# Delta-rule decay and beta rows: eight transposed broadcast columns per tile in place of a ones-matmul over masked rows

## The chip, the cores and the metric

The kernel runs on one core of one Trainium2 chip, in float32. The metric is the device time of one execution in microseconds (us). A group of runs is told by its median. One further execution was taken with the hardware profiler, and all rows below are from that one.

## The reference, cut to what matters

The program is one inference step of a two-layer decoder trunk with 512 prompt tokens and 64 sample tokens (8 sequences of 8). Layer 0 mixes tokens with a gated delta rule over 8 heads, layer 1 with a state-space scan, and each is followed by a mixture of experts. The change is inside the delta rule. This is the part that it feeds:

```python
g = jnp.cumsum(g, axis=-1)                      # log decay, summed along a chunk
k_beta = k * beta[..., None]
decay = jnp.exp(jnp.where(tril, g[..., :, None] - g[..., None, :], -jnp.inf))
a = jnp.where(strict, jnp.einsum('bhnik,bhnjk->bhnij', k_beta, k) * decay, 0.0)
qk = jnp.where(tril, jnp.einsum('bhnik,bhnjk->bhnij', q, k) * decay, 0.0)
q_dec = q * jnp.exp(g)[..., None]
```

The matrices `a` and `qk` need, for each head, the summed decay of token i along a row (the same on every partition) and that of token j along a column (one value on each partition). The first of these, and a row of beta, is what the change makes in another way.

## The kernel before, in words

Tokens are split into five tiles (t = 0 to 3 with 128 prompt tokens each, t = 4 with the 64 sample tokens). For each tile and head the kernel holds a 128x128 matrix, all 8 heads side by side in one buffer of 1024 columns.

Each engine runs its own list of instructions in the order written, and the lists meet at semaphores. There is no planner: the order is written out by hand as a loop over m, the 32 column blocks of the input projection, on TensorE, ScalarE and VectorE. In step m TensorE computes projection block `p{m}` (`project`, L835). From m = 22 on the tiles of the delta rule are interleaved. For m = 22 to 26 `decay_sums(m - 22)` (L897) writes two PSUM buffers for the tile: `gr{t}`, the summed log decay of each token, and `br{t}`, its beta. For m = 23 to 27 `products(m - 23)` (L866) writes `kk{t}` and `qk{t}`, the key-key and key-query products. Within a step the order is p, then kk and qk of the tile before, then gr and br.

PSUM is a ring of four buffers. `begin(name)` takes the next one, and waits until whoever read the buffer four names back has finished. The names run ... p22, gr0, br0, p23, kk0, qk0, gr1, br1, p24, kk1, ...; so p24 takes over the buffer of kk0, gr1 that of br0, and kk0 that of p22.

VectorE (DVE in the rows) makes in step m: a four-tap convolution of block m while m is below 24 (L2187 to L2193, from a copy that ScalarE took out of PSUM at L1718); `scores` of the tile two steps back (L2163 reads kk, L2167 reads qk, L2170 decays q); `decay_diff` (L2143 reads gr, L2146 clips); `row_masks` of the next tile (L2104, twice); and `decay_factors` (L2154, and L2155 reads br). Between L2146 and L2154 ScalarE takes an exponential (L1708). It also takes the exponential of gr itself (L1701), which VectorE awaits before L2143.

`row_masks` prepares the operands of `decay_sums`. It multiplies a 128x128 mask, repeated for the 8 heads, with a column per head: the triangle with the log decays, the identity with beta. Multiplying ones with such a matrix sums each of its columns, and gives the wanted row on all 128 partitions.

The columns are in a small table `gt`: GG is the log decay per token, GCOL its sum along the tile (copied out of PSUM in step m = 20, at L2206 and L2208, where the label `gcol` is raised at L2209), BETA is beta with the key norms multiplied in (label `read:G`, L2129).

After the loop VectorE inverts the triangular 32x32 blocks of all four prompt tiles in 31 steps (L2232, L2233), for which the blocks go through memory (L617 out, L622 back). The result goes out at L656, comes back at L636, and TensorE then begins `join_32` (L866). Meanwhile TensorE runs p28 to p31.

Of the kernel before, what the change touches and what calls it, by code (L numbers as in the profile page):

```python
# [22 lines left out]
ALU = mybir.AluOpType  # L23
# [3 lines left out]
P = 128  # L27
# [6 lines left out]
H = 8  # L34
# [21 lines left out]
IDENT, TRIU, TRIU8, ONES8, MISC, SEL, LANE = 0, 1, 2, 3, 4, 5, 6  # L56
# [34 lines left out]
class Counts:  # L91
# [5 lines left out]
    def up(self, sem, *labels, by=1):  # L97

        self.n[id(sem)] = self.n.get(id(sem), 0) + by
        for label in labels:  # L100
            if label is not None:
                self.book["at", label] = self.n[id(sem)]
        return by

    def now(self, sem):

        n = self.n.get(id(sem), 0)
        if id(sem) in self.loop:
            i, per, _ = self.loop[id(sem)]
            return i * per + n  # L110
        return n
# [29 lines left out]
def trunk(nc, d, o, book):  # L141
    units = ring_units()
    unit_no = {u: n for n, u in enumerate(units)}
    with ExitStack() as ctx:
        def sb(name, shape):
            return ctx.enter_context(nc.sbuf_tensor(name, shape, F32))

        def sem(name):
            return ctx.enter_context(nc.semaphore(name))

        counts = Counts(book)
        up, now = counts.up, counts.now
# [11 lines left out]
        cst = sb("cst", [P, N_CONST, P])  # L164
        small = sb("small", [P, 4])
        ones = sb("ones", [P, P])
# [12 lines left out]
        br = sb("br", [P, 2, 20])  # L179
        route_bias = sb("route_bias", [P, 5, 20])  # L180
        bias_rows = sb("bias_rows", [P, 1 + TS])
        gt = sb("gt", [P, 10, 5, H])
# [22 lines left out]
        EG, EX, AT, QKE, MT, KBGT, KDECT, VB, VN = range(9)  # L205
# [43 lines left out]
        BA, BB, BETA, GG, G1, G2, GCOL, GLAST, CKBG, CKDEC = range(10)  # L249
# [67 lines left out]
        dve_drained = sem("dve_drained")  # L317
# [53 lines left out]
        log_decay_ready = sem("log_decay_ready")  # L371
# [7 lines left out]
        q_decayed = sem("q_decayed")  # L379
        expert_diff_ready = sem("expert_diff_ready")  # L380
        group_diff_ready = sem("group_diff_ready")
        row_masks_ready = sem("row_masks_ready")
        s5_fin_ready = sem("s5_fin_ready")
        entry_states_ready = sem("entry_states_ready")
        x_ready = sem("x_ready")
# [20 lines left out]
        def at(label):  # L406

            return book.get(("at", label), 1)
# [17 lines left out]
        def flatbuf(name, n, w):  # L426

            return buf(name).rearrange("p b c -> p (b c)")[:, 0:n * w].rearrange("p (n w) -> p n w", w=w)
# [19 lines left out]
        def bc(ap, axis, n):  # L448

            x = ap.unsqueeze(axis)  # L450
            return x.broadcast_to([n if i == axis else s for i, s in enumerate(x.shape)])

        def of_tile(k, t):
            return tile_buf[k][t]

        def um(k, t, n, rows=None):

            rows = n if rows is None else rows
            return of_tile(k, t)[0:rows, 0:H * n].rearrange("p (h n) -> p h n", n=n)
# [5 lines left out]
        tiles = [(t, P * t, P if t < 4 else TS) for t in range(5)]  # L465
        tri = lambda t: TRIU if t < 4 else TRIU8
# [343 lines left out]
        def _(pe):  # L810
            state = {"n": 0}

            def begin(name):

                n = state["n"]
                book["use", name] = n
                book["name", n] = name
                if n >= NACC:
                    last = book["name", n - NACC]
                    pe.wait_ge(reader(last), at("read:" + last))  # L820
                state["n"] += 1
                return acc[:, n % NACC, :, :]
# [66 lines left out]
            def decay_sums(t):  # L889

                n = tiles[t][2]
                for name, k, ready in ((f"gr{t}", AT, f"ru{t}"), (f"br{t}", EX, f"rub{t}")):
                    pe.wait_ge(row_masks_ready, at(ready))
                    ps = begin(name)
                    w = min(512, H * n)
                    for b in range(H * n // w):
                        mm = pe.matmul(ps[:, b, 0:w], ones[0:n, :], of_tile(k, t)[0:n, w * b:w * b + w],  # L897
                                       start=True, stop=True)
                    mm.then_inc(acc_full, 1)

            def cols_of(t, i):
# [554 lines left out]
            for m in range(32):  # L1456
                n = unit_no["w_in", 0, m // 2]
                w = weights(n).rearrange("p (m k c) -> p m k c", m=2, k=KD)
# [21 lines left out]
            ps = begin("osum")  # L1480
            for h in range(H):
                for g in range(4):
                    mm = pe.matmul(ps[B * g:B * g + B, 0, 0:HT // 2], cst[:, SEL, 64 - h:96 - h],
                                   yT[:, h, HT // 2 * g:HT // 2 * (g + 1)], start=(h == 0), stop=(h == H - 1),
                                   skip_group_check=True)
# [19 lines left out]
            for m in range(KD):  # L1505
                n = unit_no["w_out", 0, m // 2]
                w = weights(n).rearrange("p (m k c) -> p m k c", m=2, k=KD)
                ps = begin(f"w{m}")
                for k in range(KD):
                    if m == 0:  # L1510
                        pe.wait_ge(dve_drained, at(f"onorm{k}"))
                    for b in range(2):
                        mm = pe.matmul(ps[:, b, 0:HT], w[:, m % 2, k, :], yT[:, k, HT * b:HT * b + HT],  # L1513
                                       start=(k == 0), stop=(k == KD - 1))
# [385 lines left out]
        def _(dve):  # L1900
# [8 lines left out]
            tt, ts, stt = dve.tensor_tensor, dve.tensor_scalar, dve.scalar_tensor_tensor  # L1909
# [187 lines left out]
            start(dve.memset(q_sums[:, :], 0.0))  # L2097
            step(dve.memset(k_sums, 0.0))

            def row_masks(t):  # L2100

                n = tiles[t][2]
                for k, mask, factor, label in ((AT, tri(t), GG, f"ru{t}"), (EX, IDENT, BETA, f"rub{t}")):
                    tt(um(k, t, n), bc(cst[0:n, mask, 0:n], 1, H), bc(gt[0:n, factor, t, :], 2, n), ALU.mult).then_inc(  # L2104
                        row_masks_ready, up(row_masks_ready, label))
                    dve.wait_ge(row_masks_ready, now(row_masks_ready))

            def head_sums_add(j):

                dve.wait_ge(acc_full, filled(f"l{j}"))  # L2110
# [65 lines left out]
            for m in range(28):  # L2176
                if 3 <= m < 19:
                    head_sums_add(m - 3)
                if 2 <= m < N_LATE + 2:
                    modulation(*LATE[m - 2])  # L2180
                if m < QKV:
                    dve.wait_ge(act_drained, at(f"read:p{m}"))
                    dst = qkv[:, m, 0:SEQ]
                    sdst = qkv[:, m, SEQ:T].rearrange("p (b s) -> p b s", s=LS)
                    if m == 0:
                        dve.wait_ge(acc_full, filled("adaT0_3"))
                    step(ts(dst, raw[m % 2][:, 0:SEQ], cw[:, m, 0:1], None, ALU.mult))  # L2187
                    for j in range(1, CW):
                        step(stt(dst, raw[m % 2][:, j:j + SEQ], cw[:, m, j:j + 1], dst, ALU.mult, ALU.add))  # L2189
                    dve.wait_ge(history_ready, at(f"cs{m}"))  # L2190
                    step(ts(sdst, sraw[m % 2][:, :, 0:LS], cw[:, m, 0:1], None, ALU.mult))
                    for j in range(1, CW):
                        ins = stt(sdst, sraw[m % 2][:, :, j:j + LS], cw[:, m, j:j + 1], sdst, ALU.mult, ALU.add)  # L2193
                        if j < CW - 1:
                            step(ins)
                        else:
                            ins.then_inc(conv_done, up(conv_done, f"conv{m}"))
                            dve.wait_ge(conv_done, now(conv_done))
                if m == 19:
                    dve.wait_ge(act_drained, at("k_root"))  # L2200
                    dve.reciprocal(k_root, k_root).then_inc(k_norms_ready, 1)
                    dve.wait_ge(k_norms_ready, 1)
                if m == 20:
                    dve.wait_ge(acc_full, filled("G"))
                    for b, dst in ((0, GCOL), (1, GLAST)):
                        step(dve.tensor_copy(gt[:, dst, 0:4, :],  # L2206
                                             buf("G")[:, b, 0:32].rearrange("p (t h) -> p t h", t=4)))
                        step(dve.tensor_copy(gt[0:TS, dst, 4, :], buf("G")[0:TS, b, 32:40]))  # L2208
                    tt(gt[:, G2], gt[:, GLAST], gt[:, GCOL], ALU.subtract).then_inc(  # L2209
                        log_decay_ready, up(log_decay_ready, "gcol"))  # L2210
                    dve.wait_ge(log_decay_ready, now(log_decay_ready))
                if m == 20:
                    key_norm_factors()
                if m == 21:
                    dve.wait_ge(decay_cols_ready, at("ecol"))
                    step(stt(gt[:, CKBG], gt[:, G1], -1.0, gt[:, BETA], ALU.mult, ALU.mult))
                    dve.wait_ge(acc_full, filled("p21"))
                    row_masks(0)
                if 23 <= m:
                    scores(m - 23)  # L2220
                if 22 <= m < 27:
                    decay_diff(m - 22)
                    if m < 26:
                        row_masks(m - 21)
                    decay_factors(m - 22)

            dve.wait_ge(blocks_in, 16 * 16)
# [138 lines left out]
            for m in range(KD):  # L2366
                dve.wait_ge(acc_full, filled(f"w{m}"))
                ps = buf(f"w{m}")
# [603 lines left out]
```

## Time and profile before

| | |
|---|---|
| median of three runs | 1452.92 us (1450.63 to 1453.22) |
| profiled execution, its own time | 1454.42 us |
| its span, first to last instruction | 1452.7 us |
| TensorE (PE) busy | 1298.2 us, 89% of the span |
| VectorE (DVE) busy | 628.2 us, 43% |
| ScalarE (ACT) busy | 257.0 us, 18% |
| mean granted TensorE clock | 0.921 of full |

The 1.7 us between the span and the execution's own time lie before the first and after the last instruction. Busy shares are means over the whole span; the stage of the change lasts from about 283 to 390 us. One matmul of float32 operands stands as two instructions in the profile, each with its weight load (PEld); a transpose stands as one. The duration of one matmul includes its way through the array, so a stream is priced by the distance of its starts.

### The profile page before, as it was taken

To read this page: it belongs to the slowest core of one execution; us is meant where nothing else is said; L and a number is where in the kernel's file an instruction comes from. 1 tells how busy PE (TensorE), PEld (TensorE's weight loads), DVE (VectorE), ACT (ScalarE), POOL (GpSimd) and SP (SyncE) were. 2 spreads that over 40 slices of the span, in tenths; PEclk is the share of its full clock that TensorE was granted. 3 is DMA by queue.
4 is the path that set the end of the run, shared out by engine and by line. 5 is a ranking of instruction groups with operands and counts; after the bars stand their busy time and mean duration, and the time that the engine had idled before them with its cause. 6 is when DMAs were issued, how large, how long until landed. Compare 5 with 4: busy or idle time off the path is not lost.

```text
span 1452.7 us, 23039 instructions
## 1 busy us (share of the span) xinstructions
PE 1298.2 (89%) x9490; PEld 1056.1 (73%) x9490; DVE 628.2 (43%) x1210; ACT 257.0 (18%) x358; POOL 172.7 (12%) x292
## 2 busy tenths in 40 slices
PE   5999999999989889879999669988999889999844
PEld 4777777777789867668887557887777668887634
DVE  3644444585722437433222179876121433222117
ACT  3412121343111210200000063201010300000003
POOL 0012112210000200035300210000000010000021
PEclk8899999999979979889999869968999789999986
DMA  8467557602111424559999462696421259999633
GB/s 345 194 256 290 215 223 289 260 25 62 45 41 37 143 62 135 220 188 353 393 373 356 146 259 58 116 184 188 167 73 72 94 210 357 345 354 348 265 108 145
DMA packets 109637, 290.39 MB, mean 200 GB/s; under 512 B 40368, under 2 KB 66736, under 8 KB 85744
## 3 DMA queue, kind: packets, MB, share of 16 engines
q1 hardware_dynamic: 101024, 256.68, 50.0%
q0 software_dynamic: 8528, 32.51, 6.4%
q8 instruction: 61, 1.00, 0.3%
q14 instruction: 24, 0.20, 0.0%
HBM read 243.23 MB, written 45.93 MB: 199 GB/s over the span
## 4 chain that ended last, share of the span: by engine, by line
PE 50%; DVE 6%; DMA 4%; SPq 2%; issue 2%; ACT 2%; POOL 0%; DVEq 0%; POOLq 0%; ACTq 0%
PE acc L1230 17%; PE acc L835 11%; PE acc L1238 9%; PE acc L1513 4%; PE acc L1396 2%; DVE xT L2565 1%; SPq L761 1%; PE acc L1173 1%; DVE zT L2489 1%; ACT zT L1614 1%; DMA big<-ys,row_of 1%; SPq L753 1%; DMA s_y<-big 1%; DVE big L2555 1%; DMA yT<-xs,token_of 1%
## 5 line engine op out<-in xcount | busy, mean ns | idle before, releaser
L835 PE MATMUL acc<-hT,ring 128*128 128x288 f32 x1280 | 321.0, 411 | 7.7 <-DVE hT L1930 7.7
L835 PEld LDWEIGHTS acc<-hT,ring 128*128 128x128 f32 x1280 | 242.6, 191 | 80.2 <-issue 15.4
L1230 PEld LDWEIGHTS acc<-zT,ring 128*128 128x128 f32 x2176 | 253.8, 196 | 23.8 <-issue 13.4
L1230 PE MATMUL acc<-zT,ring 128*128 128x128 f32 x2176 | 255.0, 279 | 9.0 <-DVE zT L2534 5.5
L1238 PE MATMUL acc<-ring,zT 128*128 128x512 f32 x272 | 124.9, 602 | 9.9 <-DVE zT L2489 6.1
L2489 DVE TENSOR_TENSOR zT<-zT,acc 128x256 f32<-128x256 f32 x32 | 13.5, 421 | 202.2 <-ACT zT L1614 202.2
L1238 PEld LDWEIGHTS acc<-ring,zT 128*128 128x128 f32 x272 | 48.9, 189 | 65.6 <-issue 63.3
L835 PE MATMUL acc<-yT,ring 128*128 128x288 f32 x384 | 94.3, 407 | 0.0
L835 PEld LDWEIGHTS acc<-yT,ring 128*128 128x128 f32 x384 | 72.6, 190 | 20.3 <-issue 0.5
L1614 ACT ACTIVATE zT<-acc 128x256 f32<-128x256 f32 x32 | 12.3, 385 | 388.4 <-PE acc L1230 388.4
L2497 DVE COPY yT<-acc 128x1024 f32<-128x1024 f32 x32 | 39.2, 1224 | 88.0 <-PE acc L1238 88.0
L2772 POOL DMA_INDIRECT yT<-xs,token_of x36 | 34.4, 954 | 325.1 <-PE acc L1221 270.4
L1513 PE MATMUL acc<-yT,ring 128*128 128x288 f32 x256 | 65.3, 416 | 0.9 <-DVE rb L1988 0.6
L1513 PEld LDWEIGHTS acc<-yT,ring 128*128 128x128 f32 x256 | 49.2, 194 | 15.8 <-issue 2.2
L2187 DVE TENSOR_SCALAR big<-yT,extra 128x512 f32<-128x512 f32 x24 | 12.0, 499 | 111.1 <-ACT yT L1718 111.0
L2189 DVE SCALAR_TENSOR_TENSOR big<-yT,extra,big 128x512 f32<-128x512 f32 x72 | 54.1, 752 | 2.6
L877 PE MATMUL acc<-ring,zT 128*32 128x128 f32 x1536 | 50.0, 284 | 4.9 <-DMA ring<-in_w_mod_mix 4.9
L2702 DVE TENSOR_TENSOR big<-acc,extra 128x576 f32<-128x576 f32 x8 | 6.1, 757 | 109.6 <-ACT extra L1886 109.5
L1221 PE MATMUL acc<-cst,yT 128*128 128x128 f32 x272 | 37.1, 282 | 13.5 <-DMA yT<-xs,token_of 12.4
L877 PEld LDWEIGHTS acc<-ring,zT 128*32 128x32 f32 x1536 | 42.4, 114 | 9.2 <-issue 4.2
L1302 PE MATMUL acc<-cst,big 128*128 128x128 f32 (+1 forms) x80 | 15.3, 356 | 37.3 <-DVE big L2555 37.3
L1718 ACT ACTIVATE yT<-acc 128x576 f32<-128x576 f32 x24 | 15.6, 651 | 155.7 <-PE acc L835 150.6
(469 smaller groups left out, 1626.6 us busy)
## 6 DMA issues: line engine op xcount, KB each, us to landing
ring<-in_w SPq DMA_DIRECT2D x102, 1024.0 KB, 8.3
ring<-in_w_mod_mix SPq DMA_DIRECT2D x24, 1024.0 KB, 10.8
ring<-in_w_mod_ffn SPq DMA_DIRECT2D x24, 1024.0 KB, 8.7
ring<-in_w_in SPq DMA_DIRECT2D x16, 1024.0 KB, 12.9
ys<-yT SPq DMA_DIRECT2D x32, 512.0 KB, 9.2
ring<-in_glu SPq DMA_DIRECT2D x8, 1024.0 KB, 8.5
ys<-S SPq DMA_DIRECT2D x2, 2048.0 KB, 20.9
big<-in_s SPq DMA_DIRECT2D x8, 512.0 KB, 5.7
```

Of the source, the lines that this page charges most:

```text
L835: mm = pe.matmul(ps[:, b, 0:HT], w[:, k, :], rhs[:, k, HT * b:HT * b + HT], start=(k == 0), stop=(k == KD - 1))
L877: mm = pe.matmul(ps[B * g:B * g + B, 0, 0:P], c32[:, 4 * kh + k, :], w[:, k, P * g:P * g + P], start=(kh == 0 and k == 0), stop=(kh == 1 a ...
L1221: mm = pe.transpose(xt[:, k, :], x[:, P * k:P * (k + 1)], cst[:, IDENT, :])
L1230: mm = pe.matmul(acc[:, H_ACC, x, P * f:P * (f + 1)], wv[:, f, k, :], xt[:, k, :], start=(k == 0), stop=(k == KD - 1), skip_group_check=True)
L1238: mm = pe.matmul(y[:, b, :], hd[:, P * f:P * (f + 1)], w2[:, D * f + 512 * b:D * f + 512 * (b + 1)], start=(f == 0), stop=(f == 1))
L1396: mm = pe.matmul(ps[:, b, 0:HT], w[:, x, k, :], yT[:, k, HT * b:HT * b + HT], start=(k == 0), stop=(k == KD - 1))
L1513: mm = pe.matmul(ps[:, b, 0:HT], w[:, m % 2, k, :], yT[:, k, HT * b:HT * b + HT], start=(k == 0), stop=(k == KD - 1))
L1614: act.activation(s1[j], acc[:, H_ACC, 0, 0:2 * P], ACT.Silu).then_inc(s1_ready, 1)
L2189: step(stt(dst, raw[m % 2][:, j:j + SEQ], cw[:, m, j:j + 1], dst, ALU.mult, ALU.add))
L2489: tt(hid[j], s1[j], acc[:, H_ACC, 1, 0:2 * P], ALU.mult).then_inc(hid_ready, 1)
L2497: dve.tensor_copy(yc[j], acc[:, Y_ACC + j].rearrange("p b c -> p (b c)")).then_inc(yc_ready, 1)
L2772: pool.indirect_dma_start(xc[p], None, xs[0:T, :], bass.IndirectOffsetOnAxis(ap=tokens, axis=0)).then_inc(loaded, 16)
```

## The change

`decay_sums` makes each row by eight transposes, one per head. The operand that is transposed is one column of `gt` (GCOL for gr, BETA for br), repeated along 128 columns with stride 0, and the identity streams past it. `row_masks` and its semaphore are gone from VectorE. TensorE waits instead for the two labels of step m = 20.

```diff
@@ decay_sums(t), TensorE
-                for name, k, ready in ((f"gr{t}", AT, f"ru{t}"), (f"br{t}", EX, f"rub{t}")):
-                    pe.wait_ge(row_masks_ready, at(ready))
-                    ps = begin(name)
-                    w = min(512, H * n)
-                    for b in range(H * n // w):
-                        mm = pe.matmul(ps[:, b, 0:w], ones[0:n, :], of_tile(k, t)[0:n, w * b:w * b + w],
-                                       start=True, stop=True)
+                pe.wait_ge(log_decay_ready, at("gcol"))
+                pe.wait_ge(dve_drained, at("read:G"))
+                for name, column in ((f"gr{t}", GCOL), (f"br{t}", BETA)):
+                    begin(name)
+                    out = flatbuf(name, H, n)
+                    for h in range(H):
+                        mm = pe.transpose(out[:, h, :], bc(gt[0:n, column, t, h], 1, P), cst[0:n, IDENT, 0:n])
                     mm.then_inc(acc_full, 1)
@@ VectorE
-            def row_masks(t):
-
-                n = tiles[t][2]
-                for k, mask, factor, label in ((AT, tri(t), GG, f"ru{t}"), (EX, IDENT, BETA, f"rub{t}")):
-                    tt(um(k, t, n), bc(cst[0:n, mask, 0:n], 1, H), bc(gt[0:n, factor, t, :], 2, n), ALU.mult).then_inc(
-                        row_masks_ready, up(row_masks_ready, label))
-                    dve.wait_ge(row_masks_ready, now(row_masks_ready))
@@ in step m = 21
-                    row_masks(0)
@@ in steps m = 22 to 25, between decay_diff and decay_factors
-                    if m < 26:
-                        row_masks(m - 21)
```

## Rows read from the trace of the kernel before

**Rows 1.** The page: busy time of TensorE, and the chain's shares by engine.

```profile
PE 1298.2 (89%) x9490; PEld 1056.1 (73%) x9490; DVE 628.2 (43%) x1210; ACT 257.0 (18%) x358; POOL 172.7 (12%) x292
PE 50%; DVE 6%; DMA 4%; SPq 2%; issue 2%; ACT 2%; POOL 0%; DVEq 0%; POOLq 0%; ACTq 0%
```

**Rows 2.** Windows: length; busy PE, PEld, DVE, ACT, POOL; clock, DMA share, GB/s.

```profile
290.74:305.50 14.76, 14.76 (x73) 11.17 (x72) 14.03 (x21) 5.98 (x7) 3.34 (x5) 1.00 0.07 24
320.27:335.04 14.77, 14.77 (x74) 11.18 (x73) 10.49 (x9) 6.08 (x7) 0.00 (x0) 1.00 0.20 55
```

**Rows 3.** Timeline of TensorE, 284 to 391 us: start, length, line, operands, count.

```profile
287.30 1.88 PE L897 MATMUL acc<-yT,ones 128*128 128x512 f32 x4
...
290.74 7.92 PE L835 MATMUL acc<-hT,ring 128*128 128x288 f32 x32
298.50 3.73 PE L866 MATMUL acc<-big 128*128 128x128 f32 x32
...
305.50 7.92 PE L835 MATMUL acc<-hT,ring 128*128 128x288 f32 x32
...
346.46 1.12 PE L897 MATMUL acc<-yT,ones 64*128 64x512 f32 x2
...
348.37 8.03 PE L835 MATMUL acc<-hT,ring 128*128 128x288 f32 x32
...
390.80 0.43 PE L866 MATMUL acc<-ring,yT 128*128 128x64 f32 x2 [1.15 <-DMA ring<-gdn_m]
```

**Rows 4.** Timeline of VectorE, 284 to 318 us.

```profile
294.44 1.23 DVE L2104 TENSOR_TENSOR yT<-cst,gt 128x1024 f32<-128x1024 f32 x1
...
298.22 1.22 DVE L2155 TENSOR_TENSOR yT<-acc,ring 128x1024 f32<-128x1024 f32 x1
299.50 0.50 DVE L2187 TENSOR_SCALAR big<-yT,extra 128x512 f32<-128x512 f32 x1
...
303.66 1.22 DVE L2163 TENSOR_TENSOR yT<-yT,acc 128x1024 f32<-128x1024 f32 x1
```

**Rows 5.** Timeline of ScalarE, 284 to 318 us.

```profile
294.50 1.06 ACT L1708 ACTIVATE ring<-ring 128x1024 f32<-128x1024 f32 x1 [2.91 <-DVE ring L2146]
298.75 0.65 ACT L1718 ACTIVATE yT<-acc 128x576 f32<-128x576 f32 x1 [3.19 <-PE acc L835]
```

**Rows 6.** Timeline of TensorE, 866 to 945 us: transposes between projections.

```profile
865.87 18.36 PE L835 MATMUL acc<-hT,ring 128*128 128x288 f32 x64 [7.73 <-DVE hT L1930]
884.06 1.91 PE L1323 MATMUL acc<-cst,big 128*128 128x128 f32 x16
885.81 15.69 PE L835 MATMUL acc<-hT,ring 128*128 128x288 f32 x64
```

**Rows 7.** Timeline of TensorE, 850.5 to 853 us: transposes of 64 rows.

```profile
851.07 0.71 PE L1302 MATMUL acc<-cst,big 64*128 64x64 f32 x8
851.71 1.49 PE L854 MATMUL acc<-zT,ones 128*128 128x128 f32 x11
```

**Rows 8.** Weight loads of a stride-0 column, a tile of ones, and transposed blocks.

```profile
L1122 PEld LDWEIGHTS acc<-cst,bias_rows x4: 190/190/190, 558.5 to 1070.7; 128*128 128x128 f32 x4
L897 PEld LDWEIGHTS acc<-zT,ones x8: 190/190/190, 303.4 to 334.2; 128*128 128x128 f32 x8
L1323 PEld LDWEIGHTS acc<-cst,big x64: 139/140/143, 883.8 to 939.9; 128*128 128x128 f32 x64
```

**Rows 9.** Timeline of VectorE, 344 to 391 us: the inversion's start and end.

```profile
360.21 0.19 DVE L2232 TENSOR_TENSOR ring<-ring 128x31 f32<-128x31 f32 x1
...
383.58 1.07 DVE L2234 COPY ring<-ring 128x1024 f32<-128x1024 f32 x1
```

**Rows 10.** DMA load, 349 to 356 us, in 40 equal slices.

```profile
DMA  0100000000000045363356610000000000000000
```

**Rows 11.** Windows with many transposes, columns as in rows 2.

```profile
606.00:612.00 6.00, 6.00 (x31) 6.00 (x31) 4.30 (x10) 3.63 (x4) 2.54 (x2) 0.52 0.36 143
884.00:890.00 6.00, 6.00 (x35) 5.04 (x34) 5.90 (x5) 3.31 (x3) 0.00 (x0) 1.00 0.27 81
```

More of the change, by code:

```diff
@@ L381, in trunk @@
         group_diff_ready = sem("group_diff_ready")
-        row_masks_ready = sem("row_masks_ready")
         s5_fin_ready = sem("s5_fin_ready")
```

## The prediction, made before the changed kernel was run

> **What bounds the kernel now.** I read the page's busy times first, then its chain of waits by engine, then the stage itself: windows of it, and TensorE's, VectorE's and ScalarE's timelines. The page says that TensorE is busy for 89% of the span and carries half of the chain that ends last [rows 1]. That is a mean over many stages; what counts is who waits for whom between 283 and 391 us. In the windows of steps m = 23 and m = 25 TensorE is busy for the whole of each (14.76 of 14.76 us, 14.77 of 14.77) at the full granted clock of 1.00, with next to no DMA [rows 2]. VectorE is busy for 14.03 us in the first and 10.49 in the second. So TensorE sets the pace, but in step 23 VectorE is only 0.73 us behind it: that matters below. In the timeline TensorE runs from p22 to p31 with no idle gap, and its first wait is 1.15 us before 390.80, for blocks that come back from memory [rows 3]. That last wait hangs on the chain products of tile 4, scores, inversion (360.21 to 384.65), store, load [rows 9], and so on a moment that TensorE itself sets. Whatever TensorE saves before its products of tile 4 moves both p28 to p31 and the inversion. After 391 us everything is ordered by semaphores, so I take it to move as a whole.
>
> **TensorE, prompt tiles.** Before, gr and br of a tile are two matmuls each, four instructions each in the trace. The two groups begin at 287.30 and p23 begins at 290.74: 3.44 us a tile [rows 3]. After, there are 16 transposes of 128x128. Such a stream stands later in the same trace between two projections: 16 transposes begin at 884.06 and the next projection at 885.81, which is 1.75 us, 0.109 each [rows 6]. The difference is 3.44 - 1.75 = 1.69 us a tile. The one thing that row does not have is the operand, a single column repeated with stride 0. The nearest row is the load of such a column for a matmul: 190 ns, as long as the load of an ordinary tile of ones at 190; loads for transposes take 140 [rows 8]. A repeated column is thus no dearer to load, and I take 1.75. The bounds: from below 1.69 saved; from above, if the repeated column kept each transpose at two passes like a matmul, 32 instructions would take as long as the 32 of kk and qk, where the stream of 128x128 matmuls starts at 298.50 and the four-instruction groups follow some 3.57 us later (305.50 less 3.44, less 298.50, is 3.56 [rows 3]). That is 0.12 us lost a tile.
>
> **TensorE, tile 4.** Before: from 346.46 to p27 at 348.37, 1.91 us [rows 3]. After: 16 transposes with 64 rows. Eight of these take from 851.07 to 851.71, 0.64 us [rows 7], so 16 take 1.28 and 0.63 us is saved. If they cost as much as full ones, 1.75, it is 0.16.
>
> **VectorE.** `row_masks` goes: two operations of 1.23 us for each prompt tile [rows 4], and two shorter ones for tile 4. By itself that is worth nothing, since TensorE covers it. It had a side, though: it ran while ScalarE took the exponential, so only part of it comes off the chain of VectorE. In step 22 the exponential ends at 294.50 + 1.06 = 295.56 [rows 5], while the masks hold VectorE until 296.93. Without them L2154 begins about 295.67 instead of 296.96, 1.3 us sooner, and L2155 ends at about 298.14 instead of 299.44 [rows 4].
>
> **Where the saving stops once.** p23 would now begin at 287.30 + 1.75 = 289.05 and end, 298.50 - 290.74 = 7.76 us later, at 296.81. ScalarE's copy of it (0.25 us after its end, 0.65 long [rows 5]) is done at 297.7, before VectorE is free. So the convolution of block 23 begins at about 298.2 and takes, as before, from 299.50 to 303.66, 4.16 us; then L2163 reads kk0 until 302.35 + 1.22 = 303.57 [rows 4]. p24 needs that very buffer. TensorE by itself would be there at 305.50 - 2 x 1.69 = 302.12. It waits about 1.5 us and starts p24 at 303.65: the first two tiles together give 1.85 us, not 3.38. What is queued behind the waiting p24 on TensorE is kk1, qk1, gr2 and br2; VectorE gets kk1 at about 303.65 + 7.76 + 3.57 / 2 = 313.2; what it has to do after L2163 up to L2155 of tile 1 are seven operations, the exponential among them, of at most 1.23 us each, done by 303.57 + 8.6 = 312.2. So nothing else falls behind. From step 24 on VectorE has no convolution: its own work in a step is 10.49 less two masks, 8.03 us, and the exponential's 1.06 comes in between, where a step of TensorE is 14.77 - 1.69 = 13.08 [rows 2, 4, 5]. The saving of the later tiles passes whole.
>
> **The other edits.** The two new waits are on labels raised in step 20, two steps before gr0, and take the place of two others: nothing. ScalarE's exponentials read the same rows. No DMA is added. The inversion has to have its blocks: those of tile 3 are in memory movement until the 25th slice, 349 + 25 x 0.175 = 353.4 us [rows 10], against 360.21 [rows 9], and they follow kk3, which moves too: cover of 6.8 us, hardly less afterwards.
>
> **The sum.** 1.85 (tiles 0 and 1) + 1.69 (tile 2) + 1.69 (tile 3) + 0.63 (tile 4) = 5.86 us. Against the profiled execution's own 1454.42 (span 1452.7 and 1.7 around it) that makes 1448.6; that execution stood 1.5 above the median of the runs shown, so against 1452.92 it makes 1447.1, 0.40% less. About 0.2%, 2.9 us, is what a measurement of this kernel tells from no change.
>
> **The rivals.**
> *The whole saving.* If the wait before p24 does not arise (VectorE's convolution earlier than I think), 4 x 1.69 + 0.63 = 7.39 us: 1445.5. Against it stands VectorE's 14.03 busy us of 14.76.
> *The transposes are not cheaper.* If the stride-0 operand runs in two passes, the four prompt tiles lose 0.12 each and tile 4 gains at most its 0.63: 1452.8, no change. For it speaks only that no row has a transpose of a repeated column.
> *The saving is given back.* The end of the stage does not move with TensorE (the inversion late for a reason not seen here), or a later stage falls on its waits and clock less well. It decides once 3 us or more are returned: 1450 to 1453. Against it stand the 6.8 us of cover above.
> *Slower: the clock falls behind the bursts.* Between 606 and 612 us TensorE is busy without a break, nearly all with transposes, and its granted clock is 0.52, near the lower level of 1.2 GHz [rows 11]. So a dense stream of them does not bring the clock up. If each of the five new bursts let it fall to that level for a while, the projection behind each would run slow. The price of a slow beginning is in rows 6: 64 instructions of projection after an idle stretch took 18.36 us, the same after transposes 15.69, a difference of 2.67. Five of them cost 13.4, less 5.9 saved: 1460.4. It turns to a loss from 5.86 / 5 = 1.17 us a burst. Against it: the 884 to 890 window has a burst of just this size between projections, and its clock is 1.00 [rows 11]; the new bursts are as short, with 11.3 us of matmuls between them.
> The Trainium skill has this as a rule: its page "TensorE: Matmul & The Clock Gate", section "Part 4: PE-mode transpose", says that transposes do not count as busy for the clock gate. By that rule the dense stretch from 606 us stays slow, and the trace agrees (0.52); by the rule taken for short bursts too the sum would be the 1460.4 of this rival, by the row at 884 us it is 1447.1.
>
> **How the numbers follow.** The sum as worked out 0.73; the whole saving 0.06; not cheaper 0.07; given back 0.08; clock 0.06. The predicted time is the first, 1447.1. Faster by over 0.2% takes the first two and a little of the rest: 0.80. Same: 0.14. Slower: 0.06. For the range: 7.39 saved in full and a median that scatters by 1.3 us (as the three runs do) give 1444.3 below. Above, the first case with tile 4 at 0.16 and the same scatter reaches 1448.9, and part of the given-back case is taken in up to 1450.6; what is left out above is the rest of that case, not cheaper, and the clock, 0.17 in all.
>
> **What would show it.** In the changed profile gr0 begins at 287.3 as before, and p23 at 289.05 (1.75 us for 16 single instructions of about 273 ns each). A clock of 1.00 in every step to 385 us. TensorE idle some 1.5 us before p24, released by VectorE's L2163 of tile 0, and not idle again before p28. p25 starts 3.5 us sooner than 320.27, p26 5.2 sooner, p27 5.9 sooner; the inversion begins near 354.4 and `join_32` near 384.9, still with about 1.1 us of wait on its DMA. After it all stages keep their lengths. Wrong would be: 3.5 us between gr0 and p23 (price), a wait of TensorE at another p (VectorE), a clock below 1.00 in the steps (the clock), or a `join_32` that does not move with p27 (given back).

## The result, and the profile after

The changed kernel takes 1442.95 us (median of 20 runs, 1434.96 to 1448.13), the kernel before beside it 1450.32 us (20 runs, 1440.89 to 1458.72): a ratio of 0.9948, 95% interval [0.993, 0.9965], faster by 0.5%. The time lies 4.15 us below the predicted 1447.1 and outside the range of 1444.3 to 1450.6. By that interval the difference to the kernel before is 5.1 to 10.2 us; 5.86 was forecast. The profiled execution of the changed kernel took 1441.24 us, its span is 1439.6.

The stage itself first. TensorE's timeline after; lines after 382 have moved up by one, those of VectorE by 9 or more:

```profile
287.61 1.91 PE L897 MATMUL acc<-cst,gt 128*128 128x128 f32 x16
289.36 7.93 PE L834 MATMUL acc<-hT,ring 128*128 128x288 f32 x32
...
300.69 1.91 PE L897 MATMUL acc<-cst,gt 128*128 128x128 f32 x16
304.00 8.00 PE L834 MATMUL acc<-hT,ring 128*128 128x288 f32 x32 [1.40 <-DVE yT L2154]
...
317.15 7.93 PE L834 MATMUL acc<-hT,ring 128*128 128x288 f32 x32
...
330.23 7.93 PE L834 MATMUL acc<-hT,ring 128*128 128x288 f32 x32
...
341.66 1.14 PE L897 MATMUL acc<-cst,gt 64*128 64x64 f32 x16
342.73 8.03 PE L834 MATMUL acc<-hT,ring 128*128 128x288 f32 x32
350.69 2.08 PE L865 MATMUL acc<-big 128*64 128x64 f32 x32
352.70 31.31 PE L834 MATMUL acc<-hT,ring 128*128 128x288 f32 x128
386.05 3.43 PE L865 MATMUL acc<-ring,yT 128*128 128x64 f32 x16 [2.04 <-DMA ring<-gdn_m]
```

Read it by differences of starts, against [rows 3]. From gr0 to p23 there are 1.75 us where there were 3.44. p24 waits 1.40 us, and the releaser is VectorE's L2154, which was L2163: the read of kk0. Tile 4 takes 342.73 - 341.66 = 1.07 us instead of 1.91. From gr0 to p28 (352.70) the stage is 65.09 us long; before, it was 71.04. Then look at the last row: the first heads behind the inverses wait 2.04 us for the same load that kept them 1.15 us before. From gr0 to them the gain is 103.50 - 98.44 = 5.06, so 0.9 of 5.95 us was given back there.

VectorE after, the rows that answer to [rows 4] and, the last one, [rows 9]:

```profile
297.24 1.22 DVE L2146 TENSOR_TENSOR yT<-acc,ring 128x1024 f32<-128x1024 f32 x1
298.50 0.49 DVE L2178 TENSOR_SCALAR big<-yT,extra 128x512 f32<-128x512 f32 x1
...
302.63 1.22 DVE L2154 TENSOR_TENSOR yT<-yT,acc 128x1024 f32<-128x1024 f32 x1
...
377.96 1.07 DVE L2222 COPY ring<-ring 128x1024 f32<-128x1024 f32 x1
```

Counted from gr0, which itself stands 0.31 us later in this profile, the convolution begins 1.31 us sooner (10.89 against 12.20 us behind gr0), as forecast. L2154 behind it ends at 303.85, and p24 starts 0.15 us later. That is the queue that the prediction put in the way.

Two windows, columns as in [rows 2], one from p23 to the end of the transposes behind it and one of a whole period from gr2 to gr3; then the 1.5 us of the wait with the projection behind it (TensorE alone, then clock, DMA share, GB/s):

```profile
289.36:302.60 13.24, 13.24 (x82) 11.32 (x80) 11.38 (x19) 6.66 (x7) 2.93 (x6) 1.00 0.08 27
315.40:328.48 13.08, 13.08 (x82) 11.40 (x81) 8.04 (x7) 6.22 (x7) 0.00 (x0) 1.00 0.14 37
```

```profile
302.50:304.00 1.50, 0.10 (x1) 1.00 0.00 0
304.00:311.84 7.84, 7.84 (x33) 1.00 0.17 67
```

The granted clock stays at 1.00, the upper level of 2.4 GHz, through the transposes and through the wait. A step without a convolution is 13.08 us, as forecast.

The runs themselves scatter more than the three runs shown before: a standard deviation of 3.4 us for the 20 of the changed kernel and 4.9 for the 20 of the other. It goes with the mean granted clock of each run (a correlation of -0.87 over the 20 of the changed kernel): the three slowest runs of the changed kernel (1447.5 to 1448.1 us) have 0.922, the fastest (1434.96) has 0.931.

### The profile page after: what moved, and what is told of

Its sections match the earlier page's. It is cut to its first block and busy times, and to the rows that moved or that the text cites. A ratio compares the mean times of both kernels' runs of the same rounds, so it can differ in the third digit from the quotient of the medians.

```text
span 1439.6 us, 23111 instructions
## 1 busy us (share of the span) xinstructions
PE 1284.7 (89%) x9534; PEld 1052.5 (73%) x9534; DVE 616.8 (43%) x1200; ACT 256.8 (18%) x358; POOL 170.6 (12%) x292
## 5 line engine op out<-in xcount | busy, mean ns | idle before, releaser
L1301 PEld LDWEIGHTS acc<-cst,big 128*128 128x128 f32 (+1 forms) x80 | 13.1, 198 | 41.9 <-DVE big L2543 41.6
```

The costliest lines, as they stand in the source:

```text
L1301: mm = pe.transpose(out[:, k, :], otok[t % 2][0:n, P * k:P * (k + 1)], cst[0:n, IDENT, 0:n])
```

## The experiments

Sixteen profiles stand behind this section. All lengths are differences of starts in TensorE's timeline: **stage** from gr0 to p28, **heads** from gr0 to the first heads behind the inverses, **gates** from the second layer's first increments (L1349, in the changed kernel L1348) to its first gates (L1396, L1395). Waits are TensorE's own, at p24 and at those heads. Each ratio is to the kernel before, run beside it on the same chip; a kernel without a ratio was run once, for its profile.

```
kernel          stage  p24 wait  heads   heads' wait  gates         ratio [95%]
before          71.04  none      103.50  1.15         63.96
twin_before     71.03  none      103.57  1.23         68.74         1.0011 [0.9984, 1.0037]
twin_before_2   71.03  none      103.58  1.24         64.50
twin_before_3   71.04  none      103.50  1.15         70.92
changed         65.09  1.40       98.44  2.04         62.22         0.9948 [0.993, 0.9965]
twin_after      65.08  1.40       98.46  2.07         56.78         0.994 [0.9917, 0.9962]
twin_after_2    65.08  1.40       98.40  2.01         62.81
masks_kept      68.06  2.68      100.51  1.15         62.32         0.9957 [0.9939, 0.9974]
two_pass        73.39  none      106.70  2.00         65.55         0.9982 [0.9958, 1.0006]
four_fold       87.21  none      120.58  2.06         63.22
keys_first      63.45  none       96.97  2.21         61.11         0.9913 [0.9888, 0.9937]
vec_pad         65.09  1.40       97.72  1.32         60.65         0.9925 [0.9899, 0.9952]
keys_pad        63.45  none       96.14  1.38         63.02         0.9925 [0.9901, 0.9949]
tensor_pad      71.04  none      103.69  1.34         62.44         1.0004 [0.9975, 1.0033]
code_shift      71.04  none      103.51  1.17         62.15         0.9992 [0.9966, 1.0017]
code_back       65.10  1.41       98.44  2.03         64.25         0.998 [0.9957, 1.0004]
```

**The two kernels again (twin_before, twin_after).** No edit.

> The kernel before, unchanged, timed against itself. Theory A (what lies beyond the 5.95 us won in the stage is scatter of the clock): the stage from gr0 to p28 takes 71.0 us again, while the stretch from the first new values to the sample tile, 88.1 us in the first profile, comes out otherwise by some us; ratio 1.000 with an interval that still is 0.2 to 0.3% wide. Theory B (a kernel falls on its clock spells in one fixed way, so that the change moved them): that stretch is again 88.1 us within 0.5.

> The changed kernel once more. Theory A: gr0 to p28 takes 65.1 us again, the stretch from new values to the sample tile is not 81.6 us again but between 80 and 90, and the ratio comes nearer to 1 - 5.95 / 1450 = 0.9959. Theory B: the stretch is 81.6 us again within 0.5 and the ratio stays at or below 0.995.

Stage and waits come back to 0.1 us. The gates' stretch does not: 68.74 against 63.96 and 56.78 against 62.22 us for the same programs. The ratio of the changed kernel (0.994) did not move towards the 0.9959 that theory A gives for the stage alone, so something behind the stage may have been won as well.

**The masks alone (masks_kept).** The changed kernel, with VectorE still making the masked rows, which nobody reads:

```diff
+                    row_masks(0)
...
+                    if m < 26:
+                        row_masks(m - 21)
```

> The changed kernel, but VectorE still multiplies the masked rows, which nobody reads now. My theory, that the masks cost only where p24 waits for kk0: L2163 of tile 0 ends 1.25 us later than in the changed kernel, p24 starts 1.25 us later (wait before it 2.65 instead of 1.40), all other steps keep their lengths, so gr0 to p28 takes 66.35 instead of 65.1. Rival, that VectorE's work is covered throughout: 65.1. Rival, that it is on the path in each step: 65.1 + 5 x 1.25 = 71.

The wait of p24 is 2.68 us, as expected, but the stage is 68.06 us and not 66.35. The row of p24, and two windows of TensorE from its start on:

```profile
306.48 9.69 PE L835 MATMUL acc<-hT,ring 128*128 128x288 f32 x32 [2.68 <-DVE yT L2163]
```

```profile
306.48:310.50 4.02, 4.02 (x10) 0.58 0.32 130
310.50:316.01 5.51, 5.51 (x25) 1.00 0.00 0
```

p24 took 316.01 - 306.48 = 9.53 us from its start to that of the matmuls behind it, instead of 7.84: in its first 4.02 us the granted clock is 0.58, near the lower level of 1.2 GHz. So in this one profile dropping the masked rows is worth 68.06 - 65.09 = 2.97 us of the stage: 1.28 of wait and 1.7 of clock.

**One instruction or two (two_pass).** The same operand and place, as an ordinary matmul:

```diff
-                        mm = pe.transpose(out[:, h, :], bc(gt[0:n, column, t, h], 1, P), cst[0:n, IDENT, 0:n])
+                        mm = pe.matmul(out[:, h, :], bc(gt[0:n, column, t, h], 1, P), cst[0:n, IDENT, 0:n],
+                                       start=True, stop=True, skip_group_check=True)
```

> The changed kernel with plain matmuls in place of the transposes, on the same operands. My theory, that the saving is the one pass of a transpose in place of two: 32 instructions a tile at about 0.112 us, 3.57 us a prompt tile in place of 1.75, no wait left before p24; gr0 to p28 about 71.3 (71.04 + 4 x 0.13, less up to 0.3 in tile 4), and the time that of the kernel before, ratio 1.000. Rival, that the cheaper operand (one column) or the removed masks bring the saving: gr0 to p28 stays near 65 to 67.

```profile
287.23 3.73 PE L897 MATMUL acc<-cst,gt 128*128 128x128 f32 x32
290.80 7.93 PE L834 MATMUL acc<-hT,ring 128*128 128x288 f32 x32
...
346.94 3.78 PE L897 MATMUL acc<-cst,gt 64*128 64x64 f32 x32
350.65 8.03 PE L834 MATMUL acc<-hT,ring 128*128 128x288 f32 x32
```

32 instructions and 3.57 us per prompt tile, 0.13 more than the masked rows took, and no wait at p24. Tile 4 takes 3.71 us where at most 1.91 was expected, and so the stage is 73.39 us and not 71.3: 0.116 us for each instruction, with 64 columns as with 128, where a transpose of 64 rows takes 1.07 / 16 = 0.067. The gain of the stage is that of the transpose, one instruction of 0.109 us where a matmul is two of 0.112. The total does not go with it: this kernel comes to the first heads 3.2 us later than the kernel before (106.70 against 103.50) and yet is not slower (0.9982). What it wins behind them was not found.

**Dense transposes and the clock (four_fold).** Each transpose done four times:

```diff
-                    for h in range(H):
+                    for h in 4 * list(range(H)):
```

> The changed kernel, with each of the transposes done four times over into the same place: 64 of a kind and tile instead of 16. By the rows' prices alone (0.109 us for one of 128 columns, 0.067 us for one of 64): 48 x 0.109 = 5.2 us more for each of four prompt tiles, counting both kinds by the one measured group, 3.2 us for tile 4, less the 1.4 us that p24 waited: gr0 to p28 about 65.1 + 22.8 = 87.9 us, at a granted clock of 1.00 throughout. Rival (long bursts of transposes let the clock fall to the lower level): the projections behind them take up to twice their 7.84 us, the granted clock of the stage is well under 1.00, and the stretch is over 95 us.

87.21 us against 87.9 expected by price. Two steps of it, TensorE's windows: 

```profile
286.11:304.43 18.32, 18.32 (x130) 1.00 0.00 1
304.43:322.75 18.32, 18.32 (x131) 1.00 0.13 48
```

Bursts of 64 transposes, 7 us each, leave the clock at 1.00 between projections. The clock rival falls for bursts up to this length, four times that of the change.

**The order on VectorE (keys_first).** In step 23 the read of kk0 moves ahead of the convolution (the old `scores` without it follows):

```diff
+                if 23 <= m:
+                    key_scores(m - 23)
```

> The changed kernel, with one part of the scores of tiles 0 to 3, the masking of the key scores, moved ahead of the convolution of the same step on VectorE: the projection p24 waits for that operation through the slot that it takes over, and it is what p24's 1.40 us wait ended on. Theory A (the wait is the price of the order on VectorE alone): the wait of p24 is gone, the stretch from gr0 to p28 is 65.1 - 1.4 = 63.7 us, and the whole is 1.4 us below the changed kernel. Rival (the slot is held by something else too, ScalarE's evictions or the transposes): p24 still waits over 0.7 us, on another releaser. Second rival (the convolution, now later, makes a projection wait elsewhere): the 1.4 us come back as a wait of p25 to p28 or of the tile's own work, and the stretch stays at 65.1.

The wait is gone and the stage is 63.45 us (expected 63.7). Theory A holds: the wait was the price of an order.

**Where VectorE's instructions are fetched (vec_pad).** The profile has two small DMA queues for instructions, q8 with packets of 16 KB and q14 with packets of 8 KB. I take q8 to bring TensorE's program and q14 VectorE's, so that a packet comes by the count of that engine's instructions; the runs below test this. The change takes 10 instructions from VectorE (1210 to 1200), and a packet of queue q14 fell into the store and load of the inverse blocks. This run puts ten instructions back, early and idle:

```diff
             step(dve.memset(token_of[:, :], 0))
+            for _ in range(10):
+                step(dve.memset(token_of[:, 0:1], 0))
```

> The changed kernel, with ten one-column fills of a scratch table added on VectorE within the first 20 us, where VectorE waits: as many instructions as the masked rows were, so that the packets of VectorE's instruction queue fall where they fell in the kernel before. Theory A (the 0.9 us that the first heads after the projections lost in the changed kernel come from an instruction packet in the midst of the store and load of the inverse blocks): their wait is back to 1.15 us from 2.05, the stretch from gr0 to those heads is 97.5 instead of 98.45 us, and p24's wait stays at 1.4. Rival (the loss comes from the earlier start of that transfer against other transfers): the wait stays at 2.0 to 2.1 and the stretch at 98.45.

SP's queue in the changed kernel, the store and the first load behind it, and the DMA work between the two (packets of q14; median us to landing):

```profile
379.05 0.35 SPq L655 DMA_DIRECT2D gdn_m<-ring  x1
379.44 0.42 SPq L656 DMA_DIRECT2D gdn_n<-ring  x1
383.90 0.81 SPq L635 DMA_DIRECT2D ring<-gdn_m  x2
```

```profile
q14 instruction: 1, 0.01, 0.4%
gdn_m<-ring SPq DMA_DIRECT2D x1, 512.0 KB, 3.1
gdn_n<-ring SPq DMA_DIRECT2D x1, 512.0 KB, 4.4
```

and with the ten fills, where no line of q14 stands in that window:

```profile
380.07 0.35 SPq L655 DMA_DIRECT2D gdn_m<-ring  x1
380.46 0.42 SPq L656 DMA_DIRECT2D gdn_n<-ring  x1
384.04 0.81 SPq L635 DMA_DIRECT2D ring<-gdn_m  x2
```

```profile
gdn_m<-ring SPq DMA_DIRECT2D x1, 512.0 KB, 2.6
gdn_n<-ring SPq DMA_DIRECT2D x1, 512.0 KB, 3.6
```

The trip takes 3.97 us instead of 4.85, the wait 1.32 instead of 2.04; nothing else of the stage moved. The other profiles agree: in the seven profiles with 1200 instructions on VectorE a q14 packet starts 2.5 us behind the store's issue, and the heads wait 2.00 to 2.21 us; in the nine with 1210 it starts 7.2 to 7.6 us ahead of it, and they wait 1.15 to 1.38. In keys_first, where the trip starts sooner, a packet lies in it again and the wait is 2.21.

**Both edits in one (keys_pad).**

> The two edits of the runs before in one kernel: the masking of the key scores ahead of the convolution on VectorE, and the ten early one-column fills on VectorE. Theory A (two separate causes, the wait of p24 and a packet of VectorE's instruction queue in the store and load of the inverse blocks): no wait at p24, gr0 to p28 63.5 us, the first heads wait 1.2 to 1.3 us instead of 2.0 to 2.2, gr0 to those heads 96.0 us, 2.4 below the changed kernel and 7.5 below the kernel before; the whole 0.9 us below the kernel with the key scores first, a ratio of about 0.991. Rival (the packet falls into the same transfer again, since that transfer now starts 2.8 us sooner while the packet comes by the count of instructions): the heads wait 2.0 to 2.2 us and the stretch is 97.0.

Both effects add: 96.14 us to the heads, 7.4 below the kernel before. In the total the three versions (0.9913, 0.9925, 0.9925) can't be told apart. Each is faster than the kernel before, and by their stages faster than the changed one, which their totals can't show.

**Chance spells of the clock (twin_before_2, twin_before_3, twin_after_2).** No edit.

> The kernel before, unchanged, for one more profile. Theory A (what the changed kernel gains behind the inverses beyond the waits that were named is chance, spells of the lower granted clock that fall now on dense work and now on waits): gr0 to p28 71.0 us and the first heads' wait 1.15 to 1.23 us as in the two profiles before, but the two stretches with spells differ from both by microseconds: from the first new values to the sample tile 81.5 to 88.2 us, from the second layer's increments to its gates 57 to 69 us. Rival (the changed kernel has moved the spells): the first stretch is 84.8 us or more again, where the changed kernel has had 81.6 in one of its two profiles, and the second 64.0 or more.

> The kernel before once more, unchanged. By theory A (spells by chance) the stretch from the first new values to the sample tile lies anywhere from 81.5 to 88.2 us; by the rival (spells moved by the change) it is 84.8 us or more again.

> The changed kernel, unchanged, for one more profile. Both theories: gr0 to p28 65.1 us, p24 waiting 1.40 us, the first heads waiting 2.05 us. Theory A (spells by chance): either of the lengths that the two profiles before have shown for the stretch from the first new values to the sample tile, 81.6 or 87.2 us, or one between. Rival (the spells are moved by the change): 81.6 us, as in one of the two.

From the first new values to the sample tile (L977 to L1041, one less in the changed kernel) the kernel before now took 81.48 and 81.43 us, after 88.14 and 84.84, and the changed kernel 81.37, after 81.57 and 87.17. That stretch goes by chance: the rival falls there. In the gates' stretch it stands so far: 64.0 to 70.9 us in four profiles of the kernel before, 56.8 to 62.8 in three of the changed one.

**Where TensorE's instructions are fetched (tensor_pad, code_shift, code_back).** The change adds 44 matmul instructions to TensorE (9490 to 9534). Three runs move the packets of its queue (q8) without the change, or move them back with it. The first, in the kernel before:

```diff
             pe.wait_ge(ones_ready, at("ones"))
+            for _ in range(44):
+                pe.matmul(acc[:, 0, 0, 0:32], ones[:, :], ones[:, 0:32], start=True, stop=True, skip_group_check=True)
```

> The kernel before, with 44 matmuls of 32 columns added on TensorE within the first 11 us, where TensorE waits for its input: as many as the change adds by count, so that the packets of TensorE's instruction queue fall in the later stages where they fall in the changed kernel. Nothing of the change itself is in it. Theory A (the 1.6 us that VectorE waits less for the turns tables ahead of the second layer's states are due to an instruction packet that no longer falls into that load): that wait is 1.4 to 1.5 us instead of 2.9 to 3.1, the stretch of gr0 to p28 stays at 71.0, and the whole is about 1.6 us (0.1%) below the kernel before. Rival (that load lands sooner because of what the changed kernel does ahead of it): the wait stays at 2.9 to 3.1, and the whole is that of the kernel before.

This was twice what was meant, for a matmul is two instructions, 88 in all, and they kept TensorE until 20.9 us where its input is there at 10.7, so that gr0 came at 290.75. The wait for the turns tables was 1.3 us and the gates' stretch 62.44, as theory A had it; the total was not lower. The first projection (L835) began at 50.86 us here and at 46.44 to 49.09 in the four profiles of the kernel before, so some 3 us lost early had come back by the end. The other two use a cheaper load (`acc[0:32, 0, 0, 0:32]`, `ones[:, 0:32]`), 22 times in the kernel before and 42 times in the changed one:

> The kernel before, with 22 matmuls of 32 columns on TensorE in the first 10 us, where it waits: 44 matmul instructions by the trace's count, as many as the change adds, and nothing of the change. Theory A (the gain of the second layer's stretch is the place of TensorE's instruction packets): gr0 to p28 stays 71.0 us and the first heads' wait 1.15 to 1.25, but the stretch from increments to gates is 56.8 to 63.2 us instead of 64.0 to 70.9, VectorE waits 1.3 to 1.5 us for the turns tables, and the whole is 4 to 6 us below the kernel before: a ratio of about 0.9965. Rival (the gain comes from what the change does): the stretch is 64 us or more, and the ratio 1.000.

> The changed kernel, with 42 such matmuls in the same place: 84 matmul instructions, which with the change's 44 make 128, about one packet of TensorE's instruction queue with the loads that belong to them. Theory A: the stage is as in the changed kernel (gr0 to p28 65.1, p24 waiting 1.40), but the stretch from increments to gates is back at 64 us or more, VectorE waits 2.9 us or so for the turns tables, and the whole is 4 to 6 us above the changed kernel: a ratio to the kernel before of about 0.9975. Rival: the stretch stays at 56.8 to 63.2 us and the ratio at 0.994.

The two loads in question are those of the second layer's inputs and turns tables, on one queue. DMA issues of the kernel before, then of code_shift, over the 7 to 9 us from the issue of the turns on (size, median us to landing):

```profile
s_u<-zT SPq DMA_DIRECT2D x2, 288.0 KB, 6.1
hT<-s_turns SPq DMA_DIRECT2D x1, 512.0 KB, 6.8
```

```profile
s_u<-zT SPq DMA_DIRECT2D x2, 288.0 KB, 5.2
hT<-s_turns SPq DMA_DIRECT2D x1, 512.0 KB, 5.0
```

and TensorE's first wait of the stretch, before, in the changed kernel, and in code_shift:

```profile
951.44 3.69 PE L1371 MATMUL acc<-zT,big 64*128 64x72 f32 x32 [4.84 <-DVE zT L2661]
```

```profile
940.06 3.69 PE L1370 MATMUL acc<-zT,big 64*128 64x72 f32 x32 [3.07 <-DVE zT L2649]
```

```profile
941.15 3.69 PE L1371 MATMUL acc<-zT,big 64*128 64x72 f32 x32 [2.99 <-DVE zT L2663]
```

With 44 idle instructions and nothing of the change, the kernel before has the changed kernel's stretch: its `s_u` transfer lands in 5.2 us, the wait is 2.99, the whole 62.15. With 84 more, the changed kernel has that of the kernel before: 6.0 us, 3.26 and 64.25. The late transfer goes with the packets in all sixteen profiles. In six (the four of the kernel before, two_pass and code_back) a q8 packet starts 1.9 to 2.8 us behind the first increments, and the second `s_u` transfer lands 5.5 to 6.3 us behind them; in the other ten the packet starts at 3.2 to 3.7 and the transfer lands at 4.45 to 4.61. The whole stretch sorts the same way, with 63.96 us or more in all six and 63.22 or less in all ten, but by how much is not told by single profiles, as four of one program spread over 7 us. Part of the gain seems to go back elsewhere: from L1221 to L1302, the experts of the first layer, the kernel before takes 212.38 to 213.02 us and code_back 212.35, but the changed kernel 212.91 to 214.37 and code_shift 213.70.

The totals follow only halfway. code_back is at 0.998, as expected, 0.3 to 0.4% above the changed kernel, with intervals that overlap. code_shift is at 0.9992 [0.9966, 1.0017], where 0.9965 was expected: a miss, at the edge of its interval, which does not exclude no change at all. two_pass does not fit a reading of the totals by these packets: with 124 instructions more than the kernel before it has the late transfer, 65.55 us of stretch and later heads, and its total is still not slower. code_back's wait for the turns tables (1.6 us, not 2.9) was missed as well; there only `s_u` is late.

## Why the prediction failed, step by step

**The price of a transpose: right.** 1.75 us for 16 of 128x128, to the hundredth, with the repeated column. Tile 4, mis-sized in the sum, gave 0.84 instead of 0.63 us, as 16 transposes of 64 rows take 1.07 and not 1.28. two_pass shows the upper bound (3.57 us) to be what a matmul costs.

**Where the saving stops once: right.** p24 waits 1.40 us (forecast 1.5) behind the read of kk0, and keys_first shows by removing it that nothing else held it. p25 stands 3.43 us sooner after gr0 than before (forecast 3.5), p28 5.95 (the sum had 5.86; the 0.21 us that tile 4 gave over its term and the 0.1 or so that the earlier tiles fell short of theirs nearly cancel).

**The masked rows: worth more than counted.** "By itself that is worth nothing, since TensorE covers it" with 1.3 us sooner on VectorE was the size of the wait alone; the one profile of masks_kept shows 1.7 us of clock with it, 2.97 in all.

**"After 391 us everything is ordered by semaphores, so I take it to move as a whole": the failed step.** It moved in pieces. The first heads lost 0.9 us, because 10 instructions fewer on VectorE put a fetch packet into the transfer that they wait for (shown by vec_pad; the other profiles agree). `join_32`, forecast to wait about 1.1 us on its load, waited 2.04. The gates' stretch became shorter, 60.6 us in the mean of three profiles against 67.0 in four, with 44 instructions more on TensorE. code_shift, code_back and the order of all sixteen profiles show that the transfer at its start, and with it the length, goes with that count. How much of it is in the median is not shown: code_back takes back 0.3 to 0.4% of the time, code_shift gives 0.1% with an interval that holds 0, and two_pass does not fit. How 0.9 to 1.8 us of a late transfer become the 6.4 stays open; the spells of lower clock in that stretch (0.71 and 0.61 in its first two 20-us windows before, 0.78 and 0.63 after) may be part of it, and one profile of the kernel before with a shorter first wait (3.46 us) had the longest stretch of all, 70.92.

**The base and the scatter: the other failed step, and the larger.** "Against 1452.92 it makes 1447.1", and "a median that scatters by 1.3 us (as the three runs do)". The kernel before has a median of 1450.32 over 20 runs, 2.6 us below that of the three. Against that base the sum of 5.86 makes 1444.5 and the lower bound of the range 1441.6, so that the measured 1442.95 would have lain inside. Of the miss of 4.15 us, 2.6 are base; the other 1.5 are a difference of medians of 7.37 where 5.86 was forecast. The profiles have 5.06 of the 7.37 at the first heads, so some 2.3 came behind them. That is at the edge of the noise: the interval of the difference, 5.1 to 10.2 us, holds the 5.86 too, and twin_after's 0.994 points the same way. (By its own terms the range begins at 1444.2 and the first case ends at 1448.8, a slip of 0.1 us each that changes nothing.)

**The rivals.** The whole saving: no, the wait arose. Not cheaper: no, 1.75 us. Given back: in part, 0.9 us at the first heads and for a reason not named. The clock falling behind the bursts: no. The Trainium skill, page "TensorE: Matmul & The Clock Gate", section "Part 4: PE-mode transpose", says that the full clock does not engage for transposes, because they do not count as busy in the same way. The traces do not bear it out for bursts between projections: 16 transposes (1.75 us) and 64 (7 us) ran at 1.00 here. The bursts of 16 tell little by themselves, since an idle wait of 1.40 us left the clock at 1.00 as well; those of 64 do, since an idle wait of 2.68 us in masks_kept was followed by 0.58.

## What to carry to other kernels

When TensorE makes a repeated row or column in float32, a transpose is one instruction where a matmul is two; the gain is the price per tile less whatever wait it uncovers, and here that wait could be ordered away on the other engine (keys_first). Before trusting a base, look at how far its runs spread: three runs within 2.6 us did not show a standard deviation of 3.4 to 4.9. An edit that changes an engine's instruction count also moves the packets that fetch its program, and a tight store-and-load round trip elsewhere can gain or lose by that alone, 0.9 us here; a few idle instructions in an early gap tell whether it did.

## What the runs showed of the hardware

An instruction packet in the midst of a transfer of 512 KB made that transfer land in 3.1 instead of 2.6 us, and the next in 4.4 instead of 3.6 (changed kernel and vec_pad; the same in all seven profiles with such a packet and all nine without). Between two packets of q8 lay 231 to 289 matmul and load instructions of TensorE (kernel before, the four gaps between 295 and 395 us).

A wait of TensorE of 1.40 us left its granted clock at 1.00 in the projection behind it (changed kernel); one of 2.68 us in the same place was followed by 4.02 us at 0.58 (the one profile of masks_kept). Bursts of 64 transposes, 7 us each, ran at 1.00 (four_fold).

The same program took from 56.78 to 62.81 us for one stretch (changed kernel), and from 81.43 to 88.14 for another (kernel before): a single profile says little of stages that mix waits and dense work.
